# Two of the four units of a mixer's out product in 512-column matmuls with a paired eviction

## The diff under test

Of each mixer's four out units, the second and third take the wide form: per weight tile one matmul of the high weights with the high and low parts of the tokens side by side (512 columns), then, after both tiles' high matmuls, the matmuls of the low weights (256 columns, into the second half). The third unit moves from ring D to ring A of the PSUM banks. The eviction of such a unit is for both tiles at once: ScalarE copies the second halves to SBUF, VectorE adds the copy to X, then adds the first halves.

```diff
+MIXER_WIDE = (1, 2)

+        def bank_pair(made):
+            lower = min(bank for bank, _, _ in made)
+            return slice(lower, lower + 2)

+            def wide_unit(ring, xs):
+                u, made = start_unit(2 * ring)
+                for _, p, _ in made:
+                    start_product(ring, p)
+                lower = bank_pair(made).start
+                for bank, _, _ in made:
+                    wide_highs(ps[:, bank, :], u % SLOTS, (bank - lower) * KD, xs, True, False)
+                for bank, _, (ready, _) in made:
+                    wide_lows(ps[:, bank, :], u % SLOTS, (bank - lower) * KD, xs, True).then_inc(ready, 1)

-            def out_units(src, tile_ready, between=None, begun=0, many=4, first="D"):
+            def out_units(src, tile_ready, between=None, begun=0, many=4, first="D", both=None):
                 for i in range(begun, many):
+                    if both and i in MIXER_WIDE:
+                        wide_unit("DA"[i - 1], both)
+                        continue
...
-                out_units(a, None, begun=1)
+                out_units(a, None, begun=1, both=wide_parts(LAT))
...
             def mixer_ends(gain, first="D"):              # ScalarE
+                before = None
                 for i in range(4):
-                    ring = first if i == 0 else "D"
+                    ring = first if i == 0 else "DAD"[i - 1]
                     u, made = next_unit(2 * ring)
                     if i == 3:
                         ready_sqrt()
+                    if i in MIXER_WIDE:
+                        for _, _, (s_, count) in made:
+                            wait(act, s_, count)
+                        if before:
+                            act.wait_ge(taken[before[0]], before[1] + 1)
+                        before = ring, made[1][1]
+                        nc.scalar.copy(low_slot, ps[:, bank_pair(made), S:2 * S]).then_inc(low_copied, 1)
                     for m in range(2):
                         residual_tile(made[m], 2 * i + m, gain, ring)
                     ahead(u)
...
                 for i in range(4):                        # VectorE
-                    ring = first if i == 0 else "D"
+                    ring = first if i == 0 else "DAD"[i - 1]
                     u, made = next_unit(2 * ring)
-                    for m in range(2):
+                    if i in MIXER_WIDE:
+                        for m in made:
+                            ready(m)
+                        n["low_part"] += 1
+                        dve.wait_ge(low_copied, n["low_part"])
+                        x = X[:, 2 * i:2 * i + 2, LAT]
+                        step(v.tensor_tensor(x, x, low_slot, ALU.add))
+                        sync()
+                        v.tensor_tensor(x, ps[:, bank_pair(made), 0:S], x, ALU.add).then_inc(taken[ring], 2)
+                    for m in range(2) if i not in MIXER_WIDE else ():
                         bank = ready(made[m])
                         k = 2 * i + m
                         v.tensor_tensor(X[:, k, LAT], ps[:, bank, 0:S], X[:, k, LAT], ALU.add).then_inc(taken[ring], 1)
```

More of the change, by code:

```diff
@@ L1206, in run_moba @@
                 out((4, 5, 6, 7))
-                out_units(src, None, begun=1)
+                out_units(src, None, begun=1, both=wide_parts(LAT))
             def run_conv(_):
@@ L1215, in run_conv @@
                     fm_unit("DD", a)
-                out_units([(by_hi[:, k, :], by_lo[:, k, :]) for k in range(KD)], conv_ready, first="A")
+                by = [(by_hi[:, k, :], by_lo[:, k, :], hid_both[:, :, S * k:S * k + S]) for k in range(KD)]
+                out_units([x[:2] for x in by], conv_ready, first="A", both=by)
             def gate_up(j, xs):
```

## The program it belongs to

```python
def first_block(x, norm_mix, norm_ffn, ...):
    h = x
    for i in range(DEPTH):                       # DEPTH = 4
        kind, j = i % N_MIXERS, i // N_MIXERS    # N_MIXERS = 3
        a = rms_norm(h, norm_mix[i])
        if kind == 0:
            m = nsa_mixer(a, nsa_w_in[j], nsa_w_out[j], ...)   # ends in  o @ w_out
        elif kind == 1:
            m = moba_mixer(a, moba_w_in[j], moba_w_out[j])     # ends in  o @ w_out
        else:
            m = short_conv_mixer(a, conv_w_in[j], conv_w[j], conv_w_out[j])
        h = h + m
        a = rms_norm(h, norm_ffn[i])
        h = h + swiglu(a, ffn_w_gate[i], ffn_w_up[i], ffn_w_down[i])
    return rms_norm(h, norm_final)
```

## Baseline

| | |
|---|---|
| median of 3 runs | 2199.69 us (2199.68 to 2200.41) |
| profiled execution: time, span | 2200.64 us, 2198.8 us |
| granted TensorE clock (mean) | 0.999 of full speed |
| TensorE matmul busy | 2172.7 us, 99% |
| VectorE busy | 1783.2 us, 81% |
| ScalarE busy | 1170.8 us, 53% |
| chain that ended last | PE 91%, DVE 6%, ACT 2%, issue 1% |

### Profiler output for the unedited kernel

How to read it: one execution, slowest core, us unless ns; L and a number is a source line. 1 busy time by engine, 2 the same in 40 slices (tenths; PEclk the granted TensorE clock), 3 DMA queues, 4 the chain that set the end, 5 groups by cost and what they waited for, 6 DMA issues and landing times.

```text
span 2198.8 us, 38037 instructions
## 1 busy us (share of the span) xinstructions
PE 2172.7 (99%) x15141; PEld 1946.7 (89%) x15141; DVE 1783.2 (81%) x3522; ACT 1170.8 (53%) x2051; POOL 0.2 (0%) x4
## 2 busy tenths in 40 slices
PE   9999999999999999999999999999999999999998
PEld 8888889898899988996988887898888889979998
DVE  8879978689887898888898777578877876478898
ACT  5776556565554655558655646453222236376533
POOL 0000000000000000000000000000000000000000
PEclk9999999999999999999999999999999999999999
DMA  8326665466665666670676531015454523435663
GB/s 272 123 84 235 222 213 193 166 210 234 196 220 176 208 237 201 220 222 22 229 236 201 178 125 58 20 61 181 157 187 167 166 80 106 135 98 166 208 236 120
DMA packets 115377, 372.04 MB, mean 169 GB/s; under 512 B 12416, under 2 KB 22272, under 8 KB 115200
## 3 DMA queue, kind: packets, MB, share of 16 engines
q1 hardware_dynamic: 106688, 359.97, 49.4%
q10 hardware_dynamic: 8512, 9.63, 1.4%
HBM read 367.46 MB, written 1.05 MB: 168 GB/s over the span
## 4 chain that ended last, share of the span: by engine, by line
PE 91%; DVE 6%; ACT 2%; issue 1%; DMA 0%; ACTq 0%; DVEq 0%; SPq 0%
PE ps L538 88%; DVE hid_f L2564 1%; PE ps L882 1%; DVE hid_f L2586 1%; PE ps L818 1%; PE ps L866 1%; DVE w_lo L2169 1%; PE ps L988 0%; ACT p_ring L1620 0%; DVE X L2301 0%; PE ps L806 0%; DVE a_both L2169 0%; DVE X L2448 0%; DVE recip L2580 0%; ACT hid_f L1687 0%
## 5 line engine op out<-in xcount | busy, mean ns | idle before, releaser
L538 PE MATMUL ps<-a_both,w_hi 128*128 128x256 f32 (+1 forms) x4816 | 1028.3, 328 | 1.4 <-DVE a_both L2169 0.7
L538 PEld LDWEIGHTS ps<-a_both,w_hi 128*128 128x128 f32 x4816 | 806.0, 190 | 78.0 <-DVE a_both L2169 3.4
L2169 DVE TENSOR_TENSOR w_lo<-w_raw,w_hi 128x1024 fp32r<-128x1024 f32 (+3 forms) x630 | 704.3, 1145 | 74.3 <-ACT w_hi L1480 58.3
L538 PE MATMUL ps<-a_both,w_lo 128*128 128x256 f32 (+1 forms) x3112 | 693.5, 292 | 0.0
L1480 ACT CAST w_hi<-w_raw 128x1024 fp32r<-128x1024 f32 (+3 forms) x428 | 403.8, 973 | 270.8 <-DMA w_raw<-weights 269.3
L538 PEld LDWEIGHTS ps<-a_both,w_lo 128*128 128x128 f32 x3112 | 506.3, 191 | 17.3
L538 PE MATMUL ps<-hid_both,w_hi 128*128 128x512 f32 (+2 forms) x2184 | 513.0, 347 | 0.7 <-DVE hid_both L2361 0.2
L538 PEld LDWEIGHTS ps<-hid_both,w_hi 128*128 128x128 f32 x2184 | 377.5, 189 | 54.4 <-issue 5.4
L538 PE MATMUL ps<-hid_both,w_lo 128*128 128x256 f32 (+2 forms) x1444 | 329.9, 304 | 0.0
L538 PEld LDWEIGHTS ps<-hid_both,w_lo 128*128 128x128 f32 x1444 | 229.8, 191 | 14.2
L1488 ACT CAST w_hi<-w_raw 128x1024 fp32r<-128x1024 f32 (+1 forms) x198 | 202.4, 1022 | 0.3 <-DMA w_raw<-weights 0.3
(11 more groups left out here) (261 smaller groups left out, 1938.9 us busy)
## 6 DMA issues: line engine op xcount, KB each, us to landing
w_raw<-weights SPq DMA_DIRECT2D x496, 512.0 KB, 4.5
pe_sb<-weights SPq DMA_DIRECT2D x96, 512.0 KB, 5.4
w_raw<-weights SPq DMA_DIRECT2D x64, 384.0 KB, 3.3
w_raw<-weights SPq DMA_DIRECT2D x64, 320.0 KB, 3.7
pe_sb<-na_bias ACTq DMA_DIRECT2D x32, 128.0 KB, 2.2
X<-x_t SPq DMA_DIRECT2D x2, 512.0 KB, 6.9
X<-c_rows ACTq DMA_DIRECT2D x2, 512.0 KB, 7.6
qk<-qk ACTq DMA_DIRECT2D x4, 256.0 KB, 6.2
```

The costliest lines, as they stand in the source:

```text
L538: return nc.tensor.matmul(out, stationary, moving, start=start, stop=stop)
L2169: return v.tensor_tensor(out, a, b.bitcast(F32), ALU.subtract)
```

## A guess before measuring

TensorE, busy for 99% of the span, was taken to bound the stretch; a longer, later eviction chain would cost 2.1 to 2.3 us in each of four mixers, near 8.7 us, giving 2208.3 us, range 2202.5 to 2211.5.

## Measured

About level: a run takes 0.48% more time than it did.

The changed kernel takes 2210.54 us (median of 6 runs, 2209.44 to 2211.41), against 2199.82 us before (median of 6, 2199.62 to 2200.79): a ratio of 1.0048, with a 95% interval from 1.0038 to 1.0058. The profiled execution took 2210.61 us, its span is 2208.8 us, 10.0 us longer than before. The change issues 128 matmuls fewer (15013 for 15141) and adds 8 copies on ScalarE.

What follows compares the result with a forecast made beforehand.

Steps and rivals of the forecast that it cites:

- The little gain of the wide matmuls: TensorE, out units: the wide form removes a third of the matmuls but saves about 0.2 us per unit, 1.9 us in all.
- VectorE's round: Wide units' eviction: 0.72 + 3.2 + 2.3 = 6.2 us per round, more than a wide unit's 5.5.
- The wait for the norm: Mixer end: second unit's end to the norm's reciprocal grows from 16.05 us to 18.4, less 0.25 for the earlier end.
- The way to the other side: Rival: the feed-forward's first unit hides the later chain behind its matmuls, leaving only the TensorE saving, 2197.8 us; no separate chance.
- the forecast's mechanism: Mixer end: eviction starts later and its chain lengthens by copy and second add, delaying the feed-forward 2.1 to 2.3 us per mixer.

## Review

### Why the prediction was right

The forecast was slower, 2208.3 us with 2202.5 to 2211.5 as the range; 2210.54 us were measured.

- The main cause: the paired eviction adds a ScalarE copy and a second 512-column add to a chain of VectorE and ScalarE that had little to spare: 0.44 us in a narrow unit evicted at its end, less than 0.1 us in a wide one (rounds of 5.50 and 5.56 us without copy and add, against a unit of 5.58). With only that copy and that add left out, and with them the part of the product that they carry, the kernel took 2201.54 us, within the measurement of the kernel before (ratio 1.0005, 0.9996 to 1.0014), where the change took 2210.54. In the traces 2.20 of the 2.32 us that a mixer lost go with these two instructions: 0.67 with the copy, which VectorE waits for in the first of the two wide units only, and 1.53 with the add. The two weren't removed one by one.
- The little gain of the wide matmuls was forecast as about 0.2 us in a unit, 1.9 us in all; the distances that it was taken from, 0.36 and 0.347 us per weight tile, give 1.7 us for 8 units of 16 weight tiles each. With the wide matmuls alone, evicted tile by tile and without their second halves in the sum, a mixer's end came 0.36 us earlier, 1.4 us in all; the times (ratio 0.9998, 0.9989 to 1.0007) don't resolve it.
- VectorE's round, from the first add of a unit to the first add of the next, was forecast as 6.2 us, against 5.5 for a wide unit; it measured 6.30, against 5.58. The adds were sized by a 512-column add of the feed-forward, 0.69 us; they took 0.68 to 0.69, but the second, which needs the first one's result, started 0.80 us after it where 0.72 had been put. The Trainium skill, page "VectorE: DVE Perf Modes", in the section on the TRN2 errata, gives a float32 add of two tensors as (N + 151) / 0.96 ns, which is 691 ns for 512 columns, and by the same formula an estimate of 424 ns for 256; the trace agrees, with 0.69 and 0.42 us. The add whose operands both lie in SBUF was no quicker here than the one that reads PSUM: 0.69 us each.
- The wait for the norm: 18.4 us were forecast from the second unit's end to the reciprocal. From the start of the copy behind that end to the reciprocal the trace shows 162.27 - 143.75 = 18.5 us. The forecast of 2.1 to 2.3 us per mixer met 2.32 or 2.33 in three mixers and 2.66 in the fourth, where VectorE's second add also started 0.35 us later after its first than elsewhere, for a reason that was not looked into.
- The way to the other side was that the feed-forward's first unit would have enough matmuls ahead of its waits to hide the longer chain. It did not: TensorE waited 0.49 and 0.93 us there for the weight split (1.5 us had been forecast), 0.55 for the squares and 0.32 for the reciprocal, where before the only such wait was 0.24.
- What the forecast left out: TensorE already waits 0.75 us at the start of the fourth unit, for its split. It changes nothing in the sum, since VectorE's chain, and not TensorE, sets the end: from the third unit's first add to the reciprocal VectorE only has short waits for ScalarE, 0.58 us at most.
- The total was 2.2 us low. The four mixers give 9.6 us in the traces, not 8.7. The two traced executions differ by 10.0 us and the medians by 10.7: the traced one of the kernel before took 2200.64 us, 0.8 above its median. The other 0.4 us were not traced to a place.
- That the eviction starts only when both tiles are done, the other part of the forecast's mechanism, is the smaller one: with wide matmuls and one paired add a mixer's end came 0.48 us later than with wide matmuls evicted tile by tile. With narrow matmuls, the third unit on its own banks, and both tiles of the second and third unit evicted only at the unit's end, the kernel took 2200.93 us (ratio 1.0005, 0.9995 to 1.0014). The same with all three last units on one pair of banks took 2207.97 us, since TensorE then waited 0.67 us twice per mixer for a bank. The move of the third unit to the other banks is what keeps the change free of that.
- Where the long round stands matters. With the third unit alone wide the kernel was 7.6 us slower than before, with the second alone 6.2, with both 10.7; the first two aren't apart by the times, but in the traces a mixer lost 1.79 and 1.25 us. VectorE makes up a little in a narrow unit, but once it reaches the last unit late it evicts both tiles together and loses 0.69 us: the first tile's add, and its cast and square on ScalarE, no longer run while TensorE computes the second tile. Of the 2.32 us that the change costs a mixer these are 0.69, and 1.63 are the later start of the last unit's adds.

### What to carry to other kernels

Merging matmuls that are limited by their columns saves little: here one matmul of 512 columns took 0.229 us and two of 256 took 0.240, which is 0.2 us of a 5.76 us unit. Before moving work to the engines that evict, compare their whole round per unit (adds, casts, squares, weight split) with the unit; the busy share of 81% said nothing of it, since the round was a chain across two engines with 0.44 us left. And look at what follows the last unit: here nothing behind it made up for the delay, and the feed-forward's first unit waited for it.

### What the runs showed of the hardware

- Sixteen 512-column matmuls of a wide unit took 3.82 us from the first start to the last end, the last one 0.39: one every 0.229 us. Narrow ones of 256 columns follow each other every 0.120 us, 48 in a unit of 5.76 us. Twice the columns cost 1.9 times the time, at a granted clock of 0.999 of full speed. The line of the changed kernel:

```profile
137.93 3.82 PE L544 MATMUL ps<-a_both,w_hi 128*128 128x512 f32 x16
```

- A TensorE wait of 0.67 us for a PSUM bank cost more than itself: with both tiles of narrow units evicted late, the adds of the second and third unit were 6.65 us apart (150.47 - 143.82), and 5.76 us with the third unit on other banks.
